# Cache pages with four keys to a partition, one page on 32 partitions

**Profile.** One profiled execution on the slowest core, in us unless ns is written; L12 is line 12 of the kernel. 1 busy time (PEld: TensorE's weight loads), 2 busy tenths in 40 slices (PEclk: granted clock), 3 DMA queues, 4 the chain that ended last, 5 costly groups with the idle time before them and its releaser, 6 DMA issues.

```text
span 1111.0 us, 26974 instructions
## 1 busy us (share of the span) xinstructions
PE 1040.4 (94%) x10653; PEld 961.2 (87%) x10653; DVE 627.1 (56%) x1348; ACT 376.6 (34%) x783; POOL 159.0 (14%) x257
## 2 busy tenths in 40 slices
PE   6799999999999999999999989888799899999995
PEld 5699999999999999998899987665565569999995
DVE  5467264544286656659795527578789733323332
ACT  6521211122124221134652221455446423223333
POOL 0002230000050000010340720304344200000000
PEclk8799999999999999999999999889999999999998
DMA  9435843331353433243645774748998894332213
GB/s 258 102 99 128 168 122 91 96 96 52 96 163 105 136 102 114 86 141 98 218 140 155 235 227 155 229 152 259 288 296 283 265 299 130 91 98 76 80 34 154
DMA packets 201772, 169.90 MB, mean 153 GB/s; under 512 B 37547, under 2 KB 166054, under 8 KB 200102
## 3 DMA queue, kind: packets, MB, share of 16 engines
q1 hardware_dynamic: 178566, 119.12, 38.1%
q0 software_dynamic: 11616, 29.11, 8.7%
q10 hardware_dynamic: 11496, 20.36, 5.1%
HBM read 140.89 MB, written 25.31 MB: 150 GB/s over the span
## 4 chain that ended last, share of the span: by engine, by line
PE 80%; ACT 7%; DVE 4%; issue 4%; DMA 3%; SPq 1%; ACTq 0%; POOL 0%; DVEq 0%; POOLq 0%
PE gemm L2126 13%; PE gemm L2127 13%; PE gemm L2128 13%; PE gemm L2494 6%; PE gemm L2496 6%; PE gemm L2495 6%; PE misc L2398 2%; PE gemm L2413 2%; PE misc L2202 2%; PE gemm L2443 1%; PE misc L2212 1%; PE misc L2153 1%; PE gemm L2332 1%; PE gemm L2334 1%; PE gemm L2333 1%
## 5 line engine op out<-in xcount | busy, mean ns | idle before, releaser
L2126 PE MATMUL gemm<-xh,w_hi 128*128 128x260 f32 (+2 forms) x1056 | 302.2, 286 | 0.0
L2127 PE MATMUL gemm<-xl,w_hi 128*128 128x260 f32 (+2 forms) x1056 | 300.7, 285 | 0.0
L2128 PE MATMUL gemm<-xh,w_lo 128*128 128x260 f32 (+2 forms) x1056 | 299.9, 284 | 0.0
L1321 DVE TENSOR_TENSOR w_lo<-w_raw,w_hi 128x2048 fp32r<-128x2048 f32 (+3 forms) x63 | 110.6, 1756 | 159.1 <-ACT w_hi L861 157.1
L861 ACT ACTIVATE w_hi<-w_raw 128x2048 fp32r<-128x2048 f32 (+3 forms) x63 | 90.7, 1439 | 321.8 <-PE gemm L2128 280.5
L2126 PEld LDWEIGHTS gemm<-xh,w_hi 128*128 128x128 f32 x1056 | 198.8, 188 | 0.7
L2128 PEld LDWEIGHTS gemm<-xh,w_lo 128*128 128x128 f32 x1056 | 199.1, 189 | 0.0
L2127 PEld LDWEIGHTS gemm<-xl,w_hi 128*128 128x128 f32 x1056 | 198.9, 188 | 0.0
L2494 PE MATMUL gemm<-comb_hi,w_hi 128*128 128x260 f32 x512 | 147.7, 288 | 1.2 <-DVE comb_lo L1984 1.1
L2496 PE MATMUL gemm<-comb_hi,w_lo 128*128 128x260 f32 x512 | 145.5, 284 | 0.0
L2495 PE MATMUL gemm<-comb_lo,w_hi 128*128 128x260 f32 x512 | 145.5, 284 | 0.0
(11 more groups left out here) (397 smaller groups left out, 1994.1 us busy)
## 6 DMA issues: line engine op xcount, KB each, us to landing
w_raw<-w_in SPq DMA_DIRECT2D x35, 1024.0 KB, 6.3
ckv<-cache_ckv POOLq DMA_DIRECT2D x76, 256.0 KB, 3.8
w_raw<-w_out SPq DMA_DIRECT2D x16, 1024.0 KB, 5.8
ckv<-cache_ckv SPq DMA_DIRECT2D x52, 256.0 KB, 3.6
z_d<-ev ACTq DMA_DIRECT2D x16, 260.0 KB, 2.1
w_raw<-w_glu SPq DMA_DIRECT2D x8, 512.0 KB, 4.2
yt<-x_prompt SPq DMA_DIRECT2D x4, 1024.0 KB
o_y_p<-yt SPq DMA_DIRECT2D x4, 1024.0 KB
```

Of the source, the lines that this page charges most:

```text
L1321: dve.tensor_tensor(w_lo[:, slot, 0:width], w_raw[:, slot, 0:width], w_hi[:, slot, 0:width].bitcast(F32), ALU.subtract).then_inc(w_lo_read ...
L2126: pe.matmul(acc, a, xa, start=k == 0, stop=False)
L2127: pe.matmul(acc, a, xb, start=False, stop=False)
L2128: last = pe.matmul(acc, b, xa, start=False, stop=k == k_tiles - 1)
```

**Starting point.**

| | us |
|---|---|
| median of 3 runs | 1118.61 |
| lowest, highest | 1114.28, 1121.12 |
| the profiled execution | 1112.71 |
| its span | 1111.0 |
| TensorE matmul busy | 1040.4 (94%) |
| VectorE busy | 627.1 (56%) |
| ScalarE busy | 376.6 (34%) |
| GpSimd busy | 159.0 (14%) |

**Task.**

```python
def mla_sample_attn(q_abs, q_pe, c_new, kpe_new, c_pool, kpe_pool, page_table, w_uv):
    c_past = c_pool[page_table].reshape(dbs, -1, KV_LORA)          # 8 x 2048 x 512
    kpe_past = kpe_pool[page_table].reshape(dbs, -1, QK_ROPE)      # 8 x 2048 x 64
    s_past = (jnp.einsum('bqhr,bkr->bhqk', q_abs, c_past)
              + jnp.einsum('bqhe,bke->bhqk', q_pe, kpe_past)) * SOFTMAX_SCALE
    ...
    w = jax.nn.softmax(jnp.concatenate([s_past, s_new], axis=-1), axis=-1)
    o_lat = (jnp.einsum('bhqk,bkr->bqhr', w[..., :n_past], c_past)
             + jnp.einsum('bhqk,bkr->bqhr', w[..., n_past:], c_new))
    return jnp.einsum('bqhr,rhv->bqhv', o_lat, w_uv)
```

**Patch.** In the buffer a page no longer takes one column block on all 128 partitions, with one key to a partition. It takes 32 partitions, and each of them holds four keys that follow one another in the cache. The buffer keeps its shape, and so does every read of it; a column block now holds every fourth key of each of the four pages. As both halves of a transposed group now hold keys of all four pages, the first transpose waits for everything that both issuing engines load, and the second for nothing more.

```diff
@@ -467,8 +467,10 @@
             s = i % RING
             for at_j, page in enumerate(pages):
                 half, j = halves[at_j // 2], 2 * halves[at_j // 2] + at_j % 2
-                eng.dma_start(ckv[s][:, j, :], d["cache_ckv"][0, ds(page, 1)].rearrange("a k r -> (a k) r")).then_inc(page_loaded[by_sync][s], 16)
-                eng.dma_start(kpe[s][:, j, :], d["cache_kpe"][0, ds(page, 1)].rearrange("a k r -> (a k) r")).then_inc(page_loaded[by_sync][s], 16)
+                eng.dma_start(ckv[s][32 * j:32 * j + 32].rearrange("p x r -> p (x r)"),
+                              d["cache_ckv"][0, ds(page, 1)].rearrange("a (p x) r -> (a p) (x r)", x=4)).then_inc(page_loaded[by_sync][s], 16)
+                eng.dma_start(kpe[s][32 * j:32 * j + 32].rearrange("p x e -> p (x e)"),
+                              d["cache_kpe"][0, ds(page, 1)].rearrange("a (p x) e -> (a p) (x e)", x=4)).then_inc(page_loaded[by_sync][s], 16)
 
         MX, NMS, SMS = 0, 8, 16
 
@@ -1826,8 +1828,9 @@
                 tt(comb[:, 8 + h, N_META:T_PROMPT], PVB[:], za[:, h % 2], ALU.mult).then_inc(o_gated, 1)
 
             def turn_pages(n, first, last):
-                by_sync = (1 if first == 0 else 0) if n >= RING else (1 if n == BY_SYNC else 0)
-                dve.wait_ge(page_loaded[by_sync][n % RING], loaded_counts(n)[by_sync])
+                for by_sync in range(2):
+                    if first == 0 and (n >= RING or by_sync == (1 if n == BY_SYNC else 0)):
+                        dve.wait_ge(page_loaded[by_sync][n % RING], loaded_counts(n)[by_sync])
                 if first == 0 and n >= 3:
                     dve.wait_ge(sc_ready, (n - 3) // 2 + 1)
```

**After the run.** The kernel now needs 4.6% more time.

The kernel after takes 1168.46 us (median of 4 runs, 1162.84 to 1170.94), the kernel before 1116.81 us over the same comparison: a ratio of 1.0464, with a 95% interval of 1.0425 to 1.0502. It is 52 us slower. The profiled execution has a span of 1161.1 us where it was 1111.0 us.

What follows compares the result with a forecast made beforehand. The prediction took TensorE to set the pace from 713 to 893 us, busy 132.9 of 152 us from 741 us. Sum: 1118.6 - 2.8 + 1 = 1116.8, forecast 1117 us, 8 times in 10 between 1109 and 1127.

Steps and rivals of the forecast that it cites:

- at most 2.8 us of gain: Paged-key stage, 713 to 893 us: pages landing sooner remove at most VectorE's three waits for pages, 2.8 us in all.
- 1 us of loss from the wider wait: First transpose of a group waits for all four pages, not two; both engines issue at the same moments, so 1 us.
- The fewer small packets: Paged-key stage: the 13,020 packets under 512 B should shrink about by half; lighter queues give GpSimd's 87.2 us waits nothing.
- The way to a slower time: Page writes crowd into 32 partitions, landing might double from 4 to 8 us: about 1142 us; slower by over 1%: 0.12.
- 24 times 1 us: In the slower case, 24 refills of page buffers each come late by 1 us, giving about 1142 us.
- the 11 us that it allowed: A freed page buffer is wanted about two turns, 11 us, later; issue takes 2.3 and landing 4 of it.
- No compute instruction changed: Paged-key stage: arithmetic untouched; transposes keep their 128x1024 shape at 1235 ns, and matmuls keep their shape.
- The order of keys: Scoring of past keys: their order does not matter to a softmax.

**Why the prediction was wrong.**

**The outcome and its cause.** I forecast no change (1117 us), and the kernel is 52 us slower (1168.46 for 1116.81 us). The main cause is that a page goes to 32 neighbouring partitions: writes to them went at 14.6 GB/s for an engine where they had gone at 25.8 (8192 bytes in 560 ns, against 4096 in 159 ns). With the same long rows and the same waits, but each page spread over partitions j, j+4, j+8 and so on, the kernel took 1117.84 us, a ratio to before of 1.0022 (0.9994 to 1.0049). With short rows of 2 KB on 32 neighbours it took 1167.57 us, and with a page on 64 neighbours 1168.33 us. The Trainium skill, in "SBUF — State Buffer", section "Door 1: The DMA port swizzle", says that partitions 0 to 31 and 0 to 63 reach the same 8 of 16 DMA ports, and that bits 2 to 4 and bit 6 of the partition number choose the port. The runs agree: 64 neighbours were no better than 32, while a step of 4, which by these bits reaches all 16 ports, kept the full rate. For transfers of 1 MiB the page gives 189 GB/s on partitions 0 to 31 and 328 on all 128, a ratio of 0.58; the rate of an engine here, with pages of 256 KB, fell to 0.57.

**The step that failed: the transfers taken as unchanged in cost.** The prediction counted rows and bytes to a packet, and its sum had two terms: at most 2.8 us of gain, as pages might come sooner, and 1 us of loss from the wider wait. A slower landing was not in the sum, though a page's went from 3.7 to 6.8 us. The fewer small packets are also in the kernel whose pages are spread by a step of 4, and it gained nothing from them: its ratio of 1.0022 (0.9994 to 1.0049) leaves room for less than 1 us of gain. The wider wait alone took 1114.19 us, a ratio of 0.9995 (0.9961 to 1.003): no cost is seen, though 1 us would be too small to see. What mattered was the missing term, 52 us.

**The way to a slower time was named and priced too low.** The prediction had it that 32 partitions might crowd the write and double the landing from 4 to 8 us, and put 1142 us on it, with a chance of 0.12 for slower by over 1% in any way. The landing of a latent page did nearly double, from 3.7 to 6.8 us in the median over the run. The price counted only refills that come late, and two things were wrong with it.

- The refills were priced at 24 times 1 us. That 1 us was not worked out: by the prediction's own times, issue and landing would take 2.3 + 8 = 10.3 us, within the 11 us that it allowed. Crowding the refills alone cost 29.3 us, which is near 24, but in part by luck. VectorE's waits for pages were 20.5 us in that kernel, and 9.9 us of such waits cost nothing in the kernel with all pages spread. So the rest comes through others, how much through each was not taken apart: in the kernel with crowded refills the prompt's keys landed 5.0 us after issue instead of 3.6 us and its gates 7.0 instead of 4.1 us (4.0 and 4.9 us with all pages spread). TensorE's granted clock, 1.00 from 741 to 893 us before, was 0.87 to 0.96 from 741 to 900 us there; TensorE had stood idle more in that stretch (31.30 of 40 us busy from 780 to 820 us, against 35.56 before), and a mean between the two levels, 1.2 and 2.4 GHz, means that part of the stretch ran at the lower.
- The first eight groups were priced at nothing, and no reason was given; most of them are issued from about 615 us on, long before the first transpose at 713 us. Crowding them alone cost 23.2 us. Their pages did not come too late, except for the one group that SyncE loads late (14.6 us from its last issue to its use in the kernel after, where it was 6.9). They held up weight loads that use the same DMA engines: in the kernel after, the second load of w_uk landed 19.2 us after its issue instead of 5.9 us and the third 18.6 instead of 3.2 us, the wait for w_uk grew from 10.0 to 26.5 us, and the first transpose of pages moved from 713.1 to 728.5 us.

The two parts, measured apart and each known to about 7 us, add up to 52.5 us, and so within the noise account for the whole 51.7 us.

**What was right.** No compute instruction changed: the transposes took 1234 ns for 1235. The packets under 512 bytes fell about by half, as forecast: 6,656 fewer over the run (37,547 to 30,891), which are SyncE's 52 pages with 128 rotary rows each, all in the stage that had 13,020. The order of keys was free to choose, which is also what makes the step of 4 possible.

**What to carry to other kernels.**

Judge the destination of a transfer by which partitions it hits, not by how many or by how long its rows are: here 32 partitions with a step of 4 were as good as 128, and 64 neighbours as bad as 32. Before a layout is changed, look at the DMA share of the stage; at 0.85 to 0.92 there was little room for a slower write. A mean share can hide bursts: from 600 to 700 us it was 0.64 before, and the weight loads there were held up all the same. The price is paid by every transfer that shares the engines, so look for bystanders on the chain of waits, and also in stages where the moved data itself has ample time.

**What the runs showed of the hardware.**

- A DMA engine that writes to 32 or 64 neighbouring partitions ran at 14.4 to 14.6 GB/s (the median packet of a latent page in GpSimd's queue), against 25.8 to 26.5 GB/s when the 32 or 128 partitions of a page were spread over the whole range. Packets of 4096 and of 8192 bytes were alike in it.
- Five groups (20 latent pages of 256 KB) issued early to such neighbours made a weight load of 256 KB, written to all 128 partitions, land up to 19.2 us after its issue; the slowest took 6.4 us before. The bystanders' own packets got slower too: from 622 to 648 us the 512-byte packets in SyncE's queue took 48 ns in the median where they had taken 27, and 1,496 of them ran where it had been 3,041. The Trainium skill says in "DMA: Bandwidth & Descriptors", section "Back-pressure in remote DMA", that a saturated destination port clogs the path back to the source engines and stalls their other queues. It says this of transfers between cores; the bystanders here, loads from HBM on one core, look the same, but no run shows by which path they were held up.
- A fourfold larger row saved nothing. The kernel with long rows spread by a step of 4 has 12,416 packets less than before (189,356 for 201,772) and took 1.0022 times as long, with the wider wait in it, of which no cost is seen by itself (0.9995).
